# Block 0's gated delta rule moved into the first projection, in a hybrid attention, delta-net and PEER layer

## The diff under test

- In segment 0 the chunks come in another order: first the values, queries and keys of the delta rule (v, g), then those of attention (s, a), then the gate (z). The later segments keep theirs.
- Block 0's recurrent part becomes a generator on TensorE, ScalarE and VectorE. From turn 19 of the first projection on, each turn ends with one step of it. Its loads are issued in turn 17, those of block 0's attention in later turns.
- From chunk 19 on the chunks use one PSUM bank of `va` instead of two of `zz`, and the norm sums of attention's chunks use `va` and `ox`, since `zz` and `rr` belong to the recurrent part.
- The weights for later segments are no longer stored from SBUF. They are copied from `w_in` to scratch, DRAM to DRAM: seven copies of 1 MB behind the load of `peer_w_q`, seven behind block 1's loads.
- The turns of the two sub-key tables move from block 0's attention to turns 5 and 6 of the projection.

```diff
+FIRST_PAIRS = [("v", 0), ("v", 1), ("g", 0), ("g", 1), ("g", 2), ("g", 3), ("s", 0), ("s", 1), ("s", 2), ("s", 3), ("a", 0),
+               ("a", 1), ("z", 0), ("z", 1)]
...
+ORDERS = [Chunks(FIRST_PAIRS)] + [Chunks(PAIRS)] * (NSEG - 1)
...
+FIRST_VA = 19
+RECUR0 = 19
...
-        mm_bank = [bank(zz, 0)[:, 0:ST], bank(zz, 1)[:, 0:ST]]
-        ss_bank = [bank(rr, 0)[:, 0:ST], bank(rr, 1)[:, 0:ST], bank(ox, 0)[:, 0:ST]]
+        def mm_bank(g, n):
+            return bank(va, 0)[:, 0:ST] if g == 0 and n >= FIRST_VA else bank(zz, n % 2)[:, 0:ST]
+
+        def ss_bank(g, c):
+            if g == 0 and c >= 2 * GH:
+                return (bank(va, 1) if c % 2 == 0 else bank(ox, 0))[:, 0:ST]
+            return (bank(rr, 0), bank(rr, 1), bank(ox, 0))[c % 3][:, 0:ST]
...
             def w_save(j):
-                slot, times = slot_of(0, j)
-                sp.wait_ge(w_landed[slot], 16 * (times + 1))
-                sp.dma_start(d_w[j].rearrange("p (k c) -> p k c", k=KC), w_slot(0, j)).then_inc(w_saved[slot], 16)
+                sp.dma_start(d_w[j].rearrange("p (k c) -> p k c", k=KC), w_cols(*PAIRS[j])).then_inc(w_saved, 16)
...
-                        if g == 0:
-                            w_save(n // 2)
                         if n // 2 + ahead < NP:
                             w_load(g, n // 2 + ahead)
+                    if g == 0 and n == o.gv_end + 5:
+                        stored_to(o.gv_end)
+                        tokens_stored()
+                        gdn_loads(0)
+                    if g == 0 and n == o.norm_end + 6:
+                        stored_to(o.norm_end)
+                        q_load(0)
+                        k_load(0, 0)
+                    if g == 0 and n == o.z0 + 6:
+                        stored_to(o.z0)
+                        v_load(0, 0)
...
             projection(0)
             projection_stored(0)
-            attention_loads(0)
-            for n in range(PW_FIRST):
-                sp.wait_ge(w_saved[n], 16 * len(range(n, NP, PW_FIRST)))
+            gate_load(0)
             sp.wait_ge(projected, NCH)
             sp.dma_start(w_q_sb, peer_w_q[0].rearrange("(k p) n -> p k n", p=P)).then_inc(wq_landed, 16)
+            sp.wait_ge(wq_landed, 16)
+            for j in range(NP // 2):
+                w_save(j)
...
                 elif b + 1 < NB:
                     gdn_loads(b + 1)
                     attention_loads(b + 1)
+                    if b == 0:
+                        for j in range(NP // 2, NP):
+                            w_save(j)
...
+                        if g == 0 and n >= FIRST_VA:
+                            pe.wait_ge(fold_copied, 2)
+                            pe.wait_ge(evacuated, n)
+                        elif n >= 2:
                             pe.wait_ge(evacuated, NCH * g + n - 1)
...
+                    if g == 0 and n >= RECUR0:
+                        next(first, None)
...
-            def mixing(b):
-                t0 = steps_before(b)
+            def recurrent(b):
...
+            def mixing(b):
...
+                if b:
+                    for name, k in recurrent(b):
+                        at(name, k)
```

More of the change, by code:

```diff
@@ L44 @@
 NP = len(PAIRS)
-CH = [(kind, 2 * c + j) for kind, c in PAIRS for j in range(2)]
-NCH = len(CH)
+FIRST_PAIRS = [("v", 0), ("v", 1), ("g", 0), ("g", 1), ("g", 2), ("g", 3), ("s", 0), ("s", 1), ("s", 2), ("s", 3), ("a", 0),
+               ("a", 1), ("z", 0), ("z", 1)]
+NCH = 2 * NP
 PW = 2
@@ L50, with __init__, number, convs @@
 RU, RV, RC = 9, 8, 6
[L53 to L90, removed]
+class Chunks:
+    def __init__(self, pairs):
+        self.pairs = pairs
+        self.ch = [(kind, 2 * c + j) for kind, c in pairs for j in range(2)]
+        self.z0 = min(n for n in range(NCH) if self.ch[n][0] == "z")
+        self.gv_end = max(n for n in range(NCH) if self.ch[n][0] in "gv") + 1
+        self.norm_end = max(n for n in range(NCH) if self.ch[n][0] in "gs") + 1
+    def number(self, kinds, n):
+        return sum(self.ch[m][0] in kinds for m in range(n + 1))
+    def convs(self, n):
+        return self.number("gv", n)
+    def silus(self, n):
+        return self.number("gvz", n)
+    def norms(self, n):
+        return self.number("gs", n)
+    def tokens(self, n):
+        return self.number("v", n)
+    def needs_tokens(self, n):
+        return self.ch[n][0] == "v"
+    def stored(self, n):
+        return self.ch[n][0] != "v"
+    def stores_before(self, n, slot):
+        return sum(self.stored(m) for m in range(slot, n, 4))
+ORDERS = [Chunks(FIRST_PAIRS)] + [Chunks(PAIRS)] * (NSEG - 1)
+def stores_to(g, n, slot):
+    return sum(ORDERS[s].stores_before(NCH, slot) for s in range(g)) + ORDERS[g].stores_before(n, slot)
+NORMS, CONVS, SILUS, TOKS = (count(NCH - 1) for count in (ORDERS[0].norms, ORDERS[0].convs, ORDERS[0].silus, ORDERS[0].tokens))
+FIRST_VA = 19
+RECUR0 = 19
 def v_slot(m):
@@ L126, in token_turn_pending @@
 def token_turn_pending(n):
-    return any(0 <= m < NCH and needs_tokens(m) for m in (n - 7, n - 8))
+    return any(0 <= m < NCH and ORDERS[1].needs_tokens(m) for m in (n - 7, n - 8))
 SHARES = {"start": ((6, 6, 6), (7.2, 6, 6)),
@@ L428, in hybrid_layer_kernel @@
         w_landed = [sem(f"w_landed{n}") for n in range(PW_FIRST)]
-        w_saved = [sem(f"w_saved{n}") for n in range(PW_FIRST)]
+        w_saved = sem("w_saved")
         ab_landed = sem("ab_landed")
@@ L530, in x_loads, with w_cols @@
                     sp.dma_start(areas[g].x_seg[:, n, :], x_blk[SEG * g + n]).then_inc(x_landed[n], 16)
+            def w_cols(kind, c):
+                col = PAIR_COLS[kind] + 256 * c
+                return w_in[0].rearrange("(k p) n -> p k n", p=P)[:, :, col:col + 256]
             def w_load(g, j):
@@ L540, in w_load @@
                     sp.wait_ge(best_shifted, SEG * g)
-                if g == 0 and j >= ahead:
-                    sp.wait_ge(w_saved[slot], 16 * times)
+                if g == 1 and j == 0:
+                    sp.wait_ge(w_saved, 16 * NP)
                 if g == 0:
-                    col = PAIR_COLS[PAIRS[j][0]] + 256 * PAIRS[j][1]
-                    src = w_in[0].rearrange("(k p) n -> p k n", p=P)[:, :, col:col + 256]
+                    src = w_cols(*FIRST_PAIRS[j])
                 else:
@@ L557, in projection, with stored_to, tokens_stored @@
                 ahead = PW_FIRST if g == 0 else PW
+                o = ORDERS[g]
+                def stored_to(n):
+                    for q in range(4):
+                        sp.wait_ge(o_stored[q], 16 * stores_to(g, n, q))
+                def tokens_stored():
+                    for q in range(2):
+                        sp.wait_ge(tok_stored[q], 16 * (TOKS // 2) * (g + 1))
+                    sp.wait_ge(ab_stored, 16 * SEG * (g + 1))
                 for n in range(NCH + 7):
                     m = n - 7
-                    if m >= 0 and needs_tokens(m):
-                        t = token_count(m) - 1
+                    if m >= 0 and o.needs_tokens(m):
+                        t = o.tokens(m) - 1
                         sp.wait_ge(turned_copied, TOKS * g + t + 1)
-                        sp.dma_start(d_gv[b0:b0 + SEG, :, CH[m][1] % 4, :].rearrange("b t c -> t b c"),
+                        sp.dma_start(d_gv[b0:b0 + SEG, :, o.ch[m][1] % 4, :].rearrange("b t c -> t b c"),
                                      areas[g].tok_ring[t % 2].rearrange("p (b c) -> p b c", b=SEG)).then_inc(tok_stored[t % 2], 16)
                     if n < NCH and n % 2 == 0:
-                        if g == 0:
-                            w_save(n // 2)
                         if n // 2 + ahead < NP:
                             w_load(g, n // 2 + ahead)
+                    if g == 0 and n == o.gv_end + 5:
[9 more added lines that the diff above has]
+                        v_load(0, 0)
                     m = n - 5
-                    if 0 <= m < NCH and stored(m):
-                        kind, c = CH[m]
+                    if 0 <= m < NCH and o.stored(m):
+                        kind, c = o.ch[m]
                         sp.wait_ge(normed, NCH * g + m + 1)
@@ L585, in projection @@
                             sp.dma_start(d_ab[b0 + p], areas[g].ab_out[:, 8 * p:8 * p + 8]).then_inc(ab_stored, 16)
[L586 to L593, removed]
-                        sp.wait_ge(projected, NCH * (g + 1))
[L595 to L599, removed]
+                    if g and n == o.z0 + 4:
+                        sp.wait_ge(projected, NCH * (g + 1))
+                        stored_to(o.z0)
+                        tokens_stored()
                         gdn_loads(b0)
@@ L603, in projection_stored, with k_load, v_load, q_load @@
                 for n in range(4):
-                    sp.wait_ge(o_stored[n], 16 * stores_before(NCH, n) * (g + 1))
+                    sp.wait_ge(o_stored[n], 16 * stores_to(g, NCH, n))
+            def k_load(b, j):
```

(179 more changed lines are left out.)

26 lines of the change are left out of this document (11 added, 15 removed).

## What the kernel has to compute

```python
SEQ, D_MODEL, CHUNK = 1024, 1024, 64
SB_HEADS, GDN_HEADS, PEER_HEADS, PEER_TOPK = 8, 4, 8, 16

def hybrid_layer(x, ...):
    proj = jnp.einsum('bsd,dc->bsc', rms_norm(x, norm1_w), w_in)
    sb_qkv, gdn_qkv, gdn_gate, gdn_a, gdn_b = jnp.split(proj, ...)
    sq, sk, sv = ...                                   # 8 heads of 64; sq and sk are rms-normed
    o_sb = rms_norm(stick_breaking_attention(sq, sk, sv), ...)
    qkv = silu(causal_depthwise_conv(gdn_qkv, gdn_conv_w))     # 4 taps
    gq, gk, gv = ...                                   # 4 heads of 128; gq and gk are l2-normalized
    o_gdn = gated_delta_net(gq, gk, gv, log_decay, write)      # chunks of 64: triangular solve, then state steps
    o_gdn = rms_norm(o_gdn, gdn_out_norm_w) * silu(gdn_gate)
    x = x + jnp.concatenate([o_sb, o_gdn], -1) @ w_out
    return x + peer_ffn(rms_norm(x, norm2_w), ...)

def peer_ffn(hn, w_q, sub_keys_1, sub_keys_2, u_table, v_table):
    # per token: 8 heads x 16 experts are chosen by two top-16 searches over 128 keys each
    u = u_table[eb]                                    # 128 rows of 1024 per token
    act = jax.nn.gelu(jnp.einsum('thkd,td->thk', u, xb)) * gb
    return jnp.einsum('thk,thkd->td', act, v_table[eb])        # 128 more rows per token
```

## The kernel as it stood

| what | value |
|---|---|
| time, median of 3 runs (lowest to highest) | 3422.55 us (3419.77 to 3422.59) |
| span of the profiled execution | 3425.1 us |
| busy: PE, DVE, ACT, POOL | 69%, 67%, 26%, 67% |
| chain that ended last: POOL, DVE, DMA, PE, issue | 23%, 22%, 21%, 19%, 9% |
| 20 to 110 us: PE busy, granted clock, DMA share | 82.20 of 90 us, 0.94, 0.67 |
| 110 to 180 us: PE busy, granted clock, DMA share | 43.87 of 70 us, 0.83, 0.67 |
| 180 to 250 us: PE busy, granted clock, DMA share | 51.83 of 70 us, 0.88, 0.28 |
| 400 to 500 us: DVE busy, POOL busy, DMA share | 85.59, 76.44 of 100 us, 0.94 |
| indirect gathers, all of the span | 1073.87 MB of 1258.31 MB moved |

### One profiled run, no edit

One profiled execution on the slowest core, in us unless ns is written; L12 is line 12 of the kernel. 1 busy time (PEld: TensorE's weight loads), 2 busy tenths in 40 slices (PEclk: granted clock), 3 DMA queues, 4 the chain that ended last, 5 costly groups with the idle time before them and its releaser, 6 DMA issues.

```text
span 3425.1 us, 44715 instructions
## 1 busy us (share of the span) xinstructions
PE 2346.4 (69%) x15137; PEld 1294.7 (38%) x15137; DVE 2308.4 (67%) x5581; ACT 904.6 (26%) x2550; POOL 2277.9 (67%) x2091
## 2 busy tenths in 40 slices
PE   7777646976847867768668867668757764344476
PEld 6556523654424345444244345444224420000011
DVE  3538888776788787766887787767786676444400
ACT  3323212332213222323124222324113311111122
POOL 1002775656767777776777777776777777777675
PEclk9889767988969878878778879878868885555566
DMA  7643998999999999999999999999999999999999
GB/s 231 228 155 117 308 344 311 394 380 367 355 335 399 409 390 413 409 407 407 396 373 398 410 395 413 407 408 407 405 361 397 408 394 365 403 409 409 409 402 369
DMA packets 389012, 1258.31 MB, mean 367 GB/s; under 512 B 43629, under 2 KB 92850, under 8 KB 380594
## 3 DMA queue, kind: packets, MB, share of 16 engines
q0 software_dynamic: 294912, 1073.87, 80.7%
q1 hardware_dynamic: 75442, 139.62, 11.1%
q10 hardware_dynamic: 18432, 41.95, 3.4%
HBM read 1217.50 MB, written 37.78 MB: 366 GB/s over the span
## 4 chain that ended last, share of the span: by engine, by line
POOL 23%; DVE 22%; DMA 21%; PE 19%; issue 9%; ACT 3%; DVEq 2%; ACTq 1%; SPq 0%; POOLq 0%
POOL u_ring L732 12%; DMA v_ring<-in_peer_v,idxT 12%; PE zz L1614 12%; POOL v_ring L749 10%; DVE u_ring L1168 7%; DMA u_ring<-in_peer_u,idx 6%; PE va L1614 3%; DMA u_ring<-in_peer_v,idxT 2%; PE rr L1614 1%; PE ox L1614 1%; DMA work<-d_w 1%; DVE work L1501 1%; DVE work L1444 1%; DVE work L1438 1%; DVE work L1434 1%
## 5 line engine op out<-in xcount | busy, mean ns | idle before, releaser
L732 POOL DMA_INDIRECT u_ring<-in_peer_u,idx x1024 | 1159.9, 1133 | 726.0 <-DVE work L1508 284.5
L749 POOL DMA_INDIRECT v_ring<-in_peer_v,idxT x960 | 1049.0, 1093 | 377.5 <-issue 241.2
L1168 DVE SCALAR_TENSOR_TENSOR u_ring<-u_ring,hn_t 128x1024 f32<-128x1024 f32 x896 | 1066.1, 1222 | 191.1 <-DMA u_ring<-in_peer_u,idx 185.1
L1614 PE MATMUL va<-v_ring,column 128*32 128x256 f32 x7680 | 756.7, 495 | 616.2 <-DMA v_ring<-in_peer_v,idxT 556.1
L1614 PE MATMUL zz<-work 128*128 128x256 f32 (+3 forms) x2880 | 651.7, 387 | 56.3 <-DVE work L1345 18.7
L1614 PEld LDWEIGHTS va<-v_ring,column 128*32 128x32 f32 x7680 | 193.9, 123 | 1145.0 <-DMA v_ring<-in_peer_v,idxT 906.4
L1614 PEld LDWEIGHTS zz<-work 128*128 128x128 f32 (+1 forms) x2880 | 480.1, 207 | 249.3 <-issue 136.7
L813 ACT ACTIVATE column<-onehot,wT 128x32 f32<-128x32 f32 x1024 | 285.2, 315 | 773.2 <-PE va L1614 734.1
L1168 DVE SCALAR_TENSOR_TENSOR u_ring<-u_ring,zz 128x1024 f32<-128x1024 f32 x128 | 156.2, 1221 | 170.4 <-DMA u_ring<-in_peer_u,idx 170.4
L1570 DVE TENSOR_TENSOR y_buf<-va,y_buf 128x1024 f32<-128x1024 f32 x8 | 9.8, 1221 | 172.1 <-PE va L1614 172.1
L1614 PE MATMUL rr<-work,later 128*128 128x512 f32 x144 | 94.7, 764 | 44.3 <-DVE work L1364 31.0
(11 more groups left out here) (314 smaller groups left out, 2737.0 us busy)
## 6 DMA issues: line engine op xcount, KB each, us to landing
work<-d_w SPq DMA_DIRECT2D x42, 1024.0 KB, 8.7
work<-in_w_out ACTq DMA_DIRECT2D x64, 512.0 KB, 10.0
u_ring<-in_peer_u,idx POOLq DMA_INDIRECT x1024
v_ring<-in_peer_v,idxT POOLq DMA_INDIRECT x960
work<-d_kT SPq DMA_DIRECT2D x36, 256.0 KB, 8.4
work<-d_v SPq DMA_DIRECT2D x36, 256.0 KB, 7.1
w_q_t<-in_peer_w_q SPq DMA_DIRECT2D x1, 8192.0 KB, 24.4
w_q_t<-in_w_in SPq DMA_DIRECT2D x7, 1024.0 KB, 6.0
```

The source lines that it names most:

```text
L732: g.indirect_dma_start(u_ring[:, n % RU, :], None, u_rows, bass.IndirectOffsetOnAxis(idx[b % 2][:, s:s + 1], 0)).then_inc(u_landed[n % RU] ...
L749: g.indirect_dma_start(v_row(n), None, v_rows, bass.IndirectOffsetOnAxis(idxT[b % 3][:, t:t + 1], 0)).then_inc(v_landed[slot] if slot < RV ...
L1168: v.scalar_tensor_tensor(u_ring[:, m % RU, :], u_ring[:, m % RU, :], 1.0, token, ALU.mult, ALU.mult, accum_out=dots[:, s:s + 1]).then_inc( ...
L1614: return t_.matmul(out_, lhsT, rhs, start=start, stop=stop, skip_group_check=True)
```

## Forecast, written ahead of the run

Behind block 0's search the kernel is a gather stream (DMA share 0.94) the change leaves alone, so block 0's earlier attention should reach the end: 3422.5 - 19 + 4, about 3407 us, 8 times in 10 between 3388 and 3425.

## Timing with the edit

New time over old: 1.006, so slower.

The change made the kernel slower: 3449.05 us median of 6 runs (3448.53 to 3451.64) against a median of 3424.72 us for the kernel before (6 runs, 3419.77 to 3438.95), ratio 1.006 with a 95% interval of 1.0045 to 1.0076.

What follows compares the result with a forecast made beforehand.

Steps and rivals of the forecast that it cites:

- The gathers pass on what comes ahead of them: Behind block 0's search: a gather stream the change does not touch, so attention's earlier start should reach the end.
- The recurrent part begins near 110 us: First projection: first chunks end near 31 us, ten more take about 45 us, then seven attention turns at 4 us, store and load.
- Eleven steps in 81 us, to 191 us: Recurrent part among the last chunks: nine turns of 8 us, two steps without a chunk 9 us; ends 19 us earlier.
- The allowance of 4 us for the load of x behind the 8 MB load and the copies: SyncE's queue before block 0's x: 24.4 us load and seven 1 MB copies ahead of it give back 4 us.
- The rival forecast of a slower kernel, 3440 us: Projection: lockstep turns of 11 us, not 8, add 27 us, copies 10 us; slower by over 0.2% had chance 0.12.
- The seven copies behind block 1's loads meet few transfers: Before the gathers begin: the other seven copies meet few transfers; no cost was added for them.
- the expected 19 us: Block 0's recurrent part: forecast to end near 191 us, 19 us earlier, a shift expected to reach the kernel's end.

## Looking back

### Why the prediction was wrong

The forecast was 3407 us with a range of 3388 to 3425; the kernel took 3449.05 us, 0.6% more than before. The main cause: block 0's load of x stood on SyncE's queue behind a wait for the 8 MB load of `peer_w_q` and behind seven 1 MB copies. The output projection ended at 240.3 us, but x arrived, and h, the sum of the two, could be added, only at 266.4 us, and every gather waited for what follows h. With that load alone issued first, h was added at 241.45 us, and the time was 3426.2 us, ratio 0.9992 to the kernel before.

- **The gathers pass on what comes ahead of them: held, within several us.** The first gather moved by 21.2 us and the span by 22.2. With block 0's x loaded first, the first gather came 6.4 us before that of the kernel before (288.25 against 294.61), and the span ended 4.2 us earlier. With all copies behind block 1's loads it was 7.6 and 9.1 us. With all copies ahead of x, the span grew by 7.7 us more than the first gather was late, both against the kernel after the change. These are single executions, and the six runs of the kernel before spread by 19 us, so a few us more or less cannot be read from them.
- **The recurrent part begins near 110 us: 9 us too early.** It began at 118.83 us. Most of the miss lies in the chunks ahead of it, which the forecast had done at 104 us: TensorE began the seven turns of attention's chunks at 81.95 us, where 76 was forecast, and the chunk behind them at 112.16 us. Among the chunks stood the moved turns of the sub-key tables, 1.04 us each, which the forecast did not count. Behind that VectorE waited 3.53 us for its operands' way through scratch, the last of which landed at 118.83 us.
- **Eleven steps in 81 us, to 191 us: the sum held, the end was 6 us off.** The part took 78.4 us and ended at 197.26 us. Its turns were not the even 8 us of the forecast: from one chunk's matmuls to the next it was 9.2 to 11.8 us in the first three turns behind 119.69 us and 7.2 to 7.9 us in the four behind 150.26 us. The longer turns and the shorter ones made up for each other, which is luck. So attention began 12.7 us earlier, not 19.
- **The allowance of 4 us for the load of x behind the 8 MB load and the copies: this step failed.** It was 26.1 us of waiting, from 240.3 to 266.4. The forecast had named the place on the queue, but its 4 us came from no row: at the rate of its own row for the 8 MB load, 24.4 us, seven copies of 1 MB alone come to an estimated 21 us. It also did not ask when the 8 MB load could start: it overwrites the projection's buffers, so it waits for the projection's last store, and with the steps inside the projection that was 210.29 instead of 163.80 us. From there it is 27.2 us to its landing, 16.9 us for the issue of the copies and 11.9 us for x itself. With all fourteen copies ahead of x the wait from that landing to h grew from 28.9 to 52.3 us, and with none of them ahead h was added at 240.27 us.
- **The rival forecast of a slower kernel, 3440 us: right in sign, wrong in its reason.** It put 27 us on turns of 11 us in lockstep and 10 us on the copies. One turn did take 11.8 us, but the recurrent part took 78.4 us in all, less than forecast. The wait for x behind the copies, 26.1 us, was the loss.
- **The seven copies behind block 1's loads meet few transfers: no cost was seen.** With all fourteen there the kernel took 3421.38 us, ratio 0.9982 to the kernel before (0.9967 to 0.9996), although their issue ran past the first gather.

Without the late x, little of the expected 19 us is left. Of the 12.7 us at attention's start 7.4 remain at the end of the output projection (240.3 against 247.7 us). From the copy of the recurrent part's output to the transposition of the mix for the output projection it took 22.8 us (197.26 to 220.04) instead of 20.2 (209.92 to 230.15), where VectorE first waited for a store of the values (3.02 us, ahead of the projection's last copy), and 2.9 us went into the output projection, 17.05 against 14.11 us. The granted clock was 0.82 of full speed in that stretch, and 0.98 before the change. Length times clock is 14.0 and 13.8 us, so the clock accounts for it: in the 13 us ahead of it TensorE was busy for 5.85 us at 0.50, the lower level of 1.2 GHz; before the change it was busy for 6.97 of 13.6 us at 0.63. Whether the moved turns of the sub-key tables, which had kept TensorE busy right before that stretch, are the reason was not tried.

The load of x took 5.4 us to land when it was issued ahead of the 8 MB load, and 28.4 us when it was issued 0.44 us behind that load, which landed 1.2 us before it. Behind the seven copies it took 11.9 us, and before the change, with no copies, 8.3 us. The trace agrees with the Trainium skill, "DMA: Bandwidth & Descriptors", section "Queues, rings and completion order", by which SyncE has one row of rings on the DMA engines and each ring takes its descriptors in order.

### What to carry to other kernels

A transfer that is moved off the path still has a place in a queue. For each, ask what the same engine must issue behind it, and when that is needed; an early load with a deadline goes ahead of bulk copies without one, and a wait for a landing goes on the queue only where nothing urgent stands behind it. If a buffer is reused, a longer stage also starts the next load later: here 46 us later, which turned a load that had been hidden into the head of the queue.

### What the runs showed of the hardware

Issuing copies in a row is not free. Seven DRAM-to-DRAM copies of 1 MB held SyncE for 16.9 us, and fourteen for 41.9 us. The first two took 0.68 and 0.66 us to issue, the third 1.52, and those from the fourth on 2.6 to 4.8 us each, about the 3.3 us that a copy cost at the load behind it (52.3 less 28.9 us, over seven). The load of x, 0.5 MB, took 3.82 us to issue behind the seven copies, 0.33 us when it was issued first, and 0.57 us behind the 8 MB load, whose own issue took 0.38 us. So the long issue goes with the copies that stand on the queue, and not with the size of what is issued; what about them holds SyncE was not tried. Whatever SyncE issues next is late twice: x was issued at 254.48 instead of 237.52 us, and then took 11.9 us to land, against 5.4 us when it was issued first.

An output projection of the same 32 matmul instructions took 14.11, 15.47 and 17.05 us at a granted clock of 0.98, 0.90 and 0.82 (before, with x loaded first, after); in all three TensorE was busy from its first to its last. With all copies ahead of x it took 15.41 us at 0.91, and with all behind block 1's loads 16.95 us at 0.82. TensorE's instructions ahead of it are the same in the four kernels with the change, which still differ by 1.6 us.
